# A hybrid decoder trunk on one core: the order of work where engines meet, and late blocks in the second feed-forward stage

## What was changed

Eight edits:

- `FILLED` names the recurrence steps after which fill is pulled: both `u`, all `r1`, all `oc`, and `r2` of the first half of each block, 0.92 each. Before, it was after every `u`, `r1` and `r2`.
- `ev mk 1`, with the rounding of the unit that follows it, goes ahead of the head norm `factors(2)`.
- In the inversion the selection round after `("kq", 2)` is left out and one is added at the far end, after `("y", 1, 4)`, so that the rounds between stand one place later.
- In the attention `out` of block 3 goes ahead of slot 1 instead of behind it, and with the smaller `pull(1.0)` two blocks of `v` 3 and its evacuation go behind slot 1.
- In the peeled pair `sum_squares` goes from ahead of the last group to its middle, 12 matmuls later.
- In the peeled pair of the second feed-forward stage (`late`), both gate groups run their first 6 blocks, then wait for all of `XL`, and then run their last 2.
- At the start VectorE zeroes `HH[:, 0, :]`, and TensorE runs 13 matmuls of 128x512 on it into bank 7 ahead of `ffn(0)` of the first layer, whose results nothing reads.
- In the attention ScalarE's rounding at a phase end goes behind the exponentials of pair s-1.

The diff, cut:

```diff
+FILLED = [s for s in RECURRENCE if s[0] in ("u", "r1", "oc") or s[0] == "r2" and s[2] == 0]
...
     mm("mk", 1)
+    ev("mk", 1)
     factors(2)
-    ev("mk", 1)
...
-        if i < len(INVERSION) - 5:
+        if i < len(INVERSION) - 4 and step != ("kq", 2):
             sel(1)
...
-        if step[0] in ("u", "r1", "r2"):
-            pull(1.5 if step == ("u", 1) else 0.92)
+        if step in FILLED:
+            pull(0.92)
...
             put(("sum", NB - 1))
-            pull(1.6)
+            pull(1.0)
+            put(("out", NB - 1))
         if p == 1:
             pull(9.0)
-            put(("out", NB - 1), ("hi", 16, 0, KD // 2), ("gsplit", 0))
+            put(("hi", 16, 0, KD // 2), ("gsplit", 0))
...
+                                late = 2 if peeled and q == 1 and j == 0 else 0
                                 for fs in range(2):
-                                    if peeled and j and fs:
-                                        sum_squares(2 * q)
-
...
-                                    for i, k in enumerate(x_order(m)):
+                                    for i, k in enumerate(x_order(m)[:KD - late]):
+                                        if peeled and j and fs and i == KD // 2:
+                                            sum_squares(2 * q)
...
+                                if late:
+                                    pe.wait_ge(S["xl_done"], KD * (m + 1))
+                                    for fs in range(2):
+                                        cols = slice(P * fs, P * fs + P)
+                                        for k in x_order(m)[KD - late:]:
+                                            mm = three(bank[fs][:, :], (wh[0][:, k, cols], wl[0][:, k, cols]),
+                                                       (XH[:, k, :], XL[:, k, :]), False, k == x_order(m)[-1])
+                                        mm.then_inc(S["gate_done"], 1)
...
+                    if L == 0:
+                        pe.wait_ge(G["blank"], 1)
+                        for _ in range(13):
+                            pe.matmul(bank[7][:, :], HH[:, 0, 0:P], HH[:, 0, :], start=True, stop=True)
...
                     def attention(slot):
-                        p = slot - 4
-                        if 0 <= p < N_PAIRS and phase_end(p):
...
                                                scale=scale, accum_out=rsum[:, b % 2, j:j + 1]).then_inc(S["je_done"], 1)
+                        p = slot - 4
+                        if 0 <= p < N_PAIRS and phase_end(p):
+                            b, ph, done = phase(2 * p)
...
+                dve.memset(HH[:, 0, :].bitcast(F32), 0.0).then_inc(G["blank"], 1)
```

More of the change, by code:

```diff
@@ L481 @@
 act_chain dve_chain ik_in
-x_in0 x_in1 x_in2 x_in3 cols_in cst_in out_done first_in first_hi first_lo sq_in
+x_in0 x_in1 x_in2 x_in3 cols_in cst_in out_done first_in first_hi first_lo sq_in blank
 """.split()
@@ L912, in pair @@
                                                    (XH[:, k, :], XL[:, k, :]), i == 0, i == KD - 1)
-                                    mm.then_inc(S["gate_done" if j == 0 else "up_done"], 1)
+                                    if not late:
+                                        mm.then_inc(S["gate_done" if j == 0 else "up_done"], 1)
+                                if late:
[6 more added lines that the diff above has]
+                                        mm.then_inc(S["gate_done"], 1)
                         pair(0, True)
@@ L1558, in attention @@
                     def attention(slot):
-                        p = slot - 4
-                        if 0 <= p < N_PAIRS and phase_end(p):
-                            b, ph, done = phase(2 * p)
-                            act.wait_ge(S["o_t"], done + 1)
-                            c0, c1 = (0, 3) if ph else (6, 8)
-                            act.activation(XH[:, c0:c1, b * P:(b + 1) * P],
-                                           bank[3][:, 0:P * (c1 - c0)].rearrange("p (c t) -> p c t", t=P),
-                                           ACT.Copy).then_inc(S["o_hi"], 1)
                         p = slot - 1
@@ L1581, in attention @@
                                                scale=scale, accum_out=rsum[:, b % 2, j:j + 1]).then_inc(S["je_done"], 1)
+                        p = slot - 4
+                        if 0 <= p < N_PAIRS and phase_end(p):
+                            b, ph, done = phase(2 * p)
+                            act.wait_ge(S["o_t"], done + 1)
+                            c0, c1 = (0, 3) if ph else (6, 8)
+                            act.activation(XH[:, c0:c1, b * P:(b + 1) * P],
+                                           bank[3][:, 0:P * (c1 - c0)].rearrange("p (c t) -> p c t", t=P),
+                                           ACT.Copy).then_inc(S["o_hi"], 1)
                         p = slot - 2
```

## What the kernel has to compute

```python
x = x + 0.5 * swiglu(rms_norm(x), w_gate, w_up, w_down)        # D_FF = 2816
h = rms_norm(x); p = h @ w_in                                  # columns split into groups
out_a = dsa_attention(...)      # 6 heads x 64, indexer picks 128 keys of the 512, T5 bias
out_b = gdn_mixer(...)          # 6 heads x 64, gated delta rule in chunks of 64
out_c = memory_attention(...)   # 4 heads x 64 into 256 memory tokens
x = x + concat(out_a, out_b, out_c) @ w_out
x = x + 0.5 * swiglu(rms_norm(x), w_gate, w_up, w_down)
```

## Baseline

| | us |
|---|---|
| median of 3 runs | 2229.16 |
| the profiled execution | 2232.8 |
| its span | 2231.0 |
| TensorE matmul busy | 2181.6 (98%) |
| VectorE busy | 1078.6 (48%) |
| ScalarE busy | 769.5 (34%) |
| GpSimd busy | 377.9 (17%) |
| mean granted TensorE clock | 0.992 |

### Profiler output for the unedited kernel

One profiled execution on the slowest core, in us unless ns is written; L12 is line 12 of the kernel. 1 busy time (PEld: TensorE's weight loads), 2 busy tenths in 40 slices (PEclk: granted clock), 3 DMA queues, 4 the chain that ended last, 5 costly groups with the idle time before them and its releaser, 6 DMA issues.

```text
span 2231.0 us, 33260 instructions
## 1 busy us (share of the span) xinstructions
PE 2181.6 (98%) x13836; PEld 1764.5 (79%) x13836; DVE 1078.6 (48%) x1480; ACT 769.5 (34%) x1046; POOL 377.9 (17%) x319
## 2 busy tenths in 40 slices
PE   8999999999989999999999999999999899999999
PEld 6888888777767788888888888887777677888887
DVE  5333333889637543343333333348895365433322
ACT  5222223474335422222232222235643354222211
POOL 0111013014113411101111111120241134111000
PEclk9999999999989999999999999999999899999999
DMA  5222323221111222223322222332211012222232
GB/s 186 94 94 94 99 92 119 88 95 41 50 37 33 81 94 94 94 89 104 97 99 101 94 94 85 104 134 76 76 41 68 20 39 76 96 100 104 90 96 79
DMA packets 30651, 192.43 MB, mean 86 GB/s; under 512 B 3216, under 2 KB 5392, under 8 KB 11984
## 3 DMA queue, kind: packets, MB, share of 16 engines
q1 hardware_dynamic: 30160, 189.80, 25.1%
q10 hardware_dynamic: 384, 1.07, 0.1%
HBM read 188.64 MB, written 2.10 MB: 85 GB/s over the span
## 4 chain that ended last, share of the span: by engine, by line
PE 85%; DVE 8%; ACT 3%; POOL 2%; issue 1%; DMA 0%; DVEq 0%; POOLq 0%; ACTq 0%
PE psum L868 25%; PE psum L870 25%; PE psum L869 24%; PE psum L1277 2%; PE psum L1261 1%; DVE Y L1900 1%; POOL sg L658 1%; POOL sg L654 1%; PE psum L990 1%; DVE wrk L1787 1%; PE psum L1139 1%; DVE wl L1689 1%; DVE m L1785 1%; PE psum L1154 1%; DVE acc L1772 1%
## 5 line engine op out<-in xcount | busy, mean ns | idle before, releaser
L868 PE MATMUL psum<-XH,wh 128*128 128x512 f32 x1904 | 764.9, 402 | 13.2 <-DVE XL L1649 8.4
L870 PE MATMUL psum<-XH,wl 128*128 128x512 f32 x1904 | 744.4, 391 | 0.0
L869 PE MATMUL psum<-XL,wh 128*128 128x512 f32 x1904 | 743.8, 391 | 0.0
L868 PEld LDWEIGHTS psum<-XH,wh 128*128 128x128 f32 x1904 | 358.9, 189 | 102.2 <-issue 13.3
L870 PEld LDWEIGHTS psum<-XH,wl 128*128 128x128 f32 x1904 | 358.7, 188 | 76.2
L869 PEld LDWEIGHTS psum<-XL,wh 128*128 128x128 f32 x1904 | 359.4, 189 | 73.9 <-issue 4.3
L1697 DVE TENSOR_TENSOR wl<-raw,wh 128x2048 fp32r<-128x2048 f32 x88 | 203.1, 2308 | 163.0 <-ACT wh L1343 163.0
L868 PE MATMUL psum<-HH,wh 128*128 128x512 f32 x704 | 273.9, 389 | 0.0
L869 PE MATMUL psum<-HL,wh 128*128 128x512 f32 x704 | 273.9, 389 | 0.0
L870 PE MATMUL psum<-HH,wl 128*128 128x512 f32 x704 | 273.9, 389 | 0.0
L1338 ACT ACTIVATE wh<-raw 128x2048 fp32r<-128x2048 f32 (+1 forms) x84 | 157.2, 1872 | 307.6 <-PE psum L870 307.4
(11 more groups left out here) (253 smaller groups left out, 2141.6 us busy)
## 6 DMA issues: line engine op xcount, KB each, us to landing
raw<-weights SPq DMA_DIRECT2D x143, 1024.0 KB, 5.0
raw<-weights SPq DMA_DIRECT2D x32, 896.0 KB, 4.6
xT<-xt SPq DMA_DIRECT2D x4, 512.0 KB, 6.7
memT<-memt SPq DMA_DIRECT2D x2, 1024.0 KB, 4.9
out<-xT SPq DMA_DIRECT2D x8, 256.0 KB, 5.8
stripsA<-strip_table SPq DMA_DIRECT2D x2, 768.0 KB, 7.4
raw<-weights SPq DMA_DIRECT2D x2, 512.0 KB, 7.0
stripsB<-strip_table SPq DMA_DIRECT2D x2, 512.0 KB, 7.2
```

The source lines that it names most:

```text
L868: pe.matmul(out_ap, a_hi, b_hi, start=first, stop=False)
L869: pe.matmul(out_ap, a_hi, b_lo, start=False, stop=False)
L870: return pe.matmul(out_ap, a_lo, b_hi, start=False, stop=last)
```

## Expected

TensorE bounds the kernel, busy 2181.6 of 2231.0 us. Per-layer terms of 10.85, twice 21.7, with the start 22.3, plus clock gains of 4.5 and 3, give 29.8 us: 2229.2 to 2199.4, range 2193 to 2208.

## On the chip

Change in run time: -1.2%.

The changed kernel takes 2203.27 us in the median of its runs (2202.44 to 2206.89) against 2229.47 us (2229.06 to 2231.24) of the one before on the same chip: the ratio is 0.9884, with a 95% interval of 0.9867 to 0.9901. The forecast was 2199.4 within 2193 to 2208, so the time lies in the range, and the change wins 26.2 us where 29.8 were forecast. The profiled execution is the slowest of its runs (2206.89, span 2205.1), as that of before was above its median: span against span the gain is 25.9 us.

What follows compares the result with a forecast made beforehand.

Steps and rivals of the forecast that it cites:

- Start: Kernel start, once: zero matmuls warm the clock, so the second group starts at 15.45 instead of 16.04, 0.6 us.
- Keys: Memory keys, per layer: `ev mk 1` runs earlier, so the second `mv` group's wait goes; 0.9 us, bounds 0.2 and 1.2.
- recurrence: Recurrence, per layer: ScalarE's `oc` copy no longer stands behind the evacuation of `v` 0; 1.8 us, bounds 1.2 and 1.8.
- phase ends: Attention phase ends, per layer: exponentials ahead of the `XH` copy remove two 0.95 us waits; 1.8 us, bounds 0.5 and 2.0.
- second feed-forward stage: Its start, per layer: waits for the last `XL` blocks and of `sum_squares` go; 2.75 us, bounds 1.5 and 2.8.
- slack of 0.4 us: All four stage starts: cover left between `sum_squares` and the free bank; if it fails, each 0.1 costs 0.1.
- Inversion: Inversion, per layer: selection rounds one place later remove the `y` 0 0 wait; 1.4 us, bounds 0 and 1.6.
- First slots, order: Attention's first slots, per layer: earlier `out` 3 shortens waits; 2.2 us including 0.5 for one block less before slot 0.
- 0.4 for slot 3: Attention's first slots, per layer: 0.4 us of the slots' 2.2 us, for a shorter slot 3.
- First slots, clock: Behind the attention's first slots: the low stretch stays but gets shorter; 3 of 8 us won.
- Recurrence, clock: Behind the recurrence's wait: the low stretch vanishes with the 1.43 us wait, 4.5 us in all.
- both low stretches go: Rival, recurrence and first slots: the clock heals behind both; 34.8 us won, 2194.4 us; range 2193 to 2196.5, chance 0.23.

## Looking back

### Why the prediction was right, and where it was off

*Start.* Right: 0.74 to 0.84 against 0.6, and the second group waits for `wl[0]`, as forecast, 0.86 us; it was ready at about 15.2 and not at 15.40.

*Keys, recurrence, phase ends, second feed-forward stage.* Each within 0.2 us per layer, both in the traces and when taken back. The slack of 0.4 us that I gave the bank was 0.5. The steps that carried this were to read who stands in the releaser's queue ahead of the late instruction, and to take the fixed distance behind `sum_squares` as the next bound.

*Inversion.* 1.4 was right in the second layer, in the first it was 1.0. The rounds stand one place later, and some of the short waits of `L1167 <- Y` (2.1 us in all) are what is left; I did not separate them.

*First slots, order.* 1.5 of 1.7 (and the 0.5 for one block less, as forecast). The first two steps came as worked out (slot 1 1.0 earlier, slot 2 1.5 in all), the 0.4 for slot 3 did not. The reason that I gave for slot 2 was right for the kernel before and incomplete for the changed one: I worked out the new line (evacuation, `gsplit`, exponentials), but did not see that with it the move of `out` 3 becomes needless. Nor did I see that the evacuation goes behind slot 1 through the recurrence's fill.

*First slots, clock.* This step failed. I let the low stretch shrink and gave it 3 of 8 us; it did shrink, from 10.2 to 6.8 us at the lower level, and won 0.7. Its first 3.4 us had lain over slot 2 and the wait of slot 3, where TensorE waits for the exponentials: from slot 2's logits to slot 3's it took 2.79 us with the low clock and 2.26 without. The part that costs, from slot 3 on, remained. To take half of a low stretch as its price is right only where the clock paces the work.

*Recurrence, clock.* 4.5 of 4.5 in the profiled runs: no low stretch in either layer.

*A low stretch at 490.* It cost 1.6 us in the profiled run and was in none of my terms. I had looked for low stretches only behind idle time, and had missed one of before, 3.4 us at 1600, that would have warned me.

The clock in the first slots and the low stretch at 490 make 2.3 + 1.6 us, the inversion 0.4, the slots' order and the second stage 0.5, less 0.7 that the start, the keys and the phase ends gave on top: 4.1 us, against the 3.9 by which 29.8 was above 25.9. So the forecast stands on the order, 22.1 of 22.3 us; of the clock's 7.5 the traces gave 3.6. How often the clock falls differs from run to run by more than that (2227.5 to 2236.5 us for one kernel), and that the medians were as far apart as the two profiled runs is luck. The rival "both low stretches go" is the kernel with the filled slots: there they went in its trace, and its time, 2199.9, is 3.4 below the changed kernel's, not the 5 that I had put between the two cases.

### What to carry to other kernels

When TensorE waits, look at the queue of the engine that releases it: here nearly every wait was a short ready instruction behind one that waited for something else, and exchanging the two was worth the idle time plus about 0.1 us, again and again. Before two edits are made for one wait, work out the line that remains after the first; the second can be worth nothing, or cost. And take the clock off before comparing runs that are 1 to 5 us apart: two kernels of this study differ by 3 us in order and not at all in their medians. But take it off at what the low stretches cost where they lie; over a wait that is less than half their length.

### What the runs showed of the chip that I had not expected

- The granted clock fell to its lower level although TensorE had no idle time: windows 490 to 494 and 1586 to 1590, with PEclk 0.57, behind 3.5 us of narrow matmuls (six rows of the trace with 128 x 128 in 0.82 us, six with 6 rows in 2.84). Wide matmuls between them didn't prevent it.
- The same order gives a low stretch in one layer or run and none in the next (5 of 6 behind the wait of 1.43 us, 7 of 18 behind three of about 1 us and one of 0.45). In the 25 timed runs of the kernel before this alone spreads the time over 9 us, at 2.2 us per thousandth of mean clock.
- No low stretch followed where matmuls whose result nobody reads filled the waits: 0 of 2 in the recurrence, 0 of 4 in the slots.
- At the very start the clock column reads 1.00 while the first matmuls are 0.43 us apart (8.67, 9.23, 9.66 in the kernel without zero matmuls). In the kernel without late blocks, where the same distances begin at 9.05, the column reads 0.50 from 9 to 12. So at the start the distances tell the rate, not the column.
- VectorE's product of 128 x 384 took 0.61 us where it began 0.1 us before GpSimd's first cast, and that cast took 1.41 instead of 1.04; it took 1.47 in the kernel before, where a row of casts was under way. That a cast is under way isn't the whole condition: in the kernel before with `out` 3 moved VectorE's difference of 128 x 512 took 0.69 at 650.29, inside a cast, and 1.46 at 644.12 in the changed kernel, 0.13 behind the start of one.
